# Hybrid decoder block: work of the state-space branch moved to GpSimd, its taps and gate laid out another way, loads reordered

## The diff under test

- The product x * norm1_g goes from VectorE to GpSimd (`xg`), and VectorE only scales by the row's factor (`xn`).
- The four `CAi` tables are made on GpSimd, in eight pieces (`pt`), and VectorE keeps the `CAr` ones.
- The angles of CS (`cc`) go from the end of the front phase on VectorE to GpSimd at the start of the main phase, and their sine (`rot`) goes to the main phase with them. The first `r1` and the end of the first bisection wait for them.
- The sums ahead of the scan (`r2`) and behind it (`bk`) go to GpSimd, and VectorE keeps the products and the scan.
- The taps KR and M00 are stored group first, so that the 128 taps of a group are contiguous. The eight copies from KR into M00 now have pieces of at most 256 bytes.
- The gate works by blocks of 512 tokens, writes contiguous tokens, and each block is stored once its four tiles are done.
- Loads: the small state-space inputs go ahead of the first x tile, Wq and Wkv follow the first and third product on GpSimd, and of the eight front conversions the first two wait for x tiles 12 and 15 and the others come between later steps. The planner spaces the main phase's conversions by 6 us each.

```diff
-        add("DVE", "xn", ("xn", tt), 1.6, [("st", tt)], prio=1, ring="XB", freer=("tx", tt))
+        add("DVE", "rn", ("rn", tt), 0.15, [("st", tt)], prio=0)
+        add("POOL", "xg", ("xg", tt), 2.6, [("st", tt)], prio=0)
+        add("DVE", "xn", ("xn", tt), 0.65, [("xg", tt), ("rn", tt)], prio=0, ring="XB", freer=("tx", tt))
...
-    for i in range(4):
-        af = [("m1", 7), ("wt", 7), ("kk", 7), ("km", 15)] if i == 0 else []
-        add("DVE", "cs", ("cc", i), [2.1, 2.1, 4.1, 4.0][i], af, prio=1)
-    add("ACT", "tab", ("rot", 0), 5.0, [("cc", 3)], prio=1)
+    add("POOL", "wl", ("wl", 0), 0.8, [("xg", 0)], prio=0.5)
+    add("POOL", "wl", ("wl", 1), 0.8, [("xg", 2)], prio=0.5)
+    add("POOL", "rho", ("rho", 0), 2.2, [("exk", 0)], prio=3)
+    for i in range(8):
+        add("POOL", "pt", ("pt", i), 4.4, [("ch", 9)], prio=2)
+    for i in range(N_CONV_A):
+        add("POOL", "cv", ("cv", i), 0.8, [("xn", [12, 15][i])] if i < 2 else [("km", 2 * i)], prio=1)
...
+    for i in range(6):
+        add("POOL", "cc", ("cc", i), [4.8, 2.5, 2.5, 4.8, 2.5, 4.8][i], [], prio=0.3)
+    add("ACT", "rot", ("rot", 0), 5.5, [("cc", 5)], prio=0.3)
     for n in range(8):
         add("PE", "stm", ("stm", n), 1.9, [], prio=0.6, ring="PR", freer=("r1", n))
-        add("DVE", "s5", ("r1", n), 1.45, [("stm", n)], prio=0.6, ring="PP", freer=("bk", n))
-        add("DVE", "s5", ("r2", n), 0.8, [], prio=0.6)
-        add("DVE", "s5", ("scn", n), 1.25, [], prio=0.6)
-        add("DVE", "s5", ("bk", n), 2.0, [], prio=0.6)
+        add("DVE", "s5", ("r1", n), 1.45, [("stm", n), ("rot", 0)], prio=0.6, ring="PP", freer=("bk", n))
+        add("POOL", "s5p", ("r2", n), 1.5, [("r1", n)], prio=0.5)
+        add("DVE", "s5b", ("scn", n), 1.25, [("r2", n)], prio=0.6)
+        add("DVE", "s5b", ("bq", n), 1.35, [], prio=0.6)
+        add("POOL", "s5q", ("bk", n), 1.5, [("bq", n)], prio=0.5)
...
-        add("SP", "spy", ("spy", b), 2.5, [("yo", 15)], prio=0)
+        add("SP", "spy", ("spy", b), 2.5, [("yo", 4 * b + 3)], prio=0)
     for i in range(N_CONV_A, len(CONVS)):
-        add("POOL", "cv", ("cv", i), 0.85, [("cv", i - 1)] if i > N_CONV_A else [], prio=1, apart=0.0 if i > N_CONV_A else 0.0)
+        add("POOL", "cv", ("cv", i), 0.85, [("cv", i - 1)] if i > N_CONV_A else [], prio=1, apart=6.0 if i > N_CONV_A else 0.0)
...
-    M00 = S5_.take([128, 128, 32], BF16)
+    M00 = S5_.take([128, 32, 128], BF16)
...
-                tables(e, q, ("c", q, 1), CTr, CTi, CAi, ALU.subtract, PWN, PK[:, 1], 17)
-                yield
-
-        def tables(e, q, key, V0, V1, out, op, P0, P1, k1):
-            sl = slice(4 * q, 4 * q + 4)
+
+        def tables(e, sl, key, done, ta, tb, V0, V1, out, op, P0, P1, k1):
...
-                    e.scalar_tensor_tensor(out=xnb[tt % 3], in0=xbuf[tt % 3], scalar=rs1[:, tt:tt + 1], in1=g1b, op0=ALU.mult, op1=ALU.mult).then_inc(xn.sem, xn.up(tt))
+                    e.tensor_scalar(out=xnb[tt % 3], in0=xbuf[tt % 3], scalar1=rs1[:, tt:tt + 1], scalar2=None, op0=ALU.mult).then_inc(xn.sem, xn.up(tt))
...
-                    kr = KR[:, :, g0:g0 + 8].rearrange("p t (q g2) -> p g2 q t", g2=2)[:, n % 2]
+                    kr = KR[:, g0:g0 + 8, :].rearrange("p (q g2) t -> p g2 q t", g2=2)[:, n % 2]
...
-                else:
-                    n = st[1]
-                    if n == 0:
-                        e.wait_ge(m1_mm.sem, m1_mm.at(7))
-                        e.wait_ge(w_tr.sem, w_tr.at(7))
-                        e.wait_ge(k_mm.sem, k_mm.at(7))
-                        i = e.tensor_tensor(out=CS[:, 0], in0=TK.unsqueeze(2).to_broadcast([128, 16, 128]), in1=IOK.unsqueeze(1).to_broadcast([128, 16, 128]), op=ALU.mult)
-                    elif n == 1:
-                        i = e.tensor_scalar(out=CS[:, 1], in0=CS[:, 0], scalar1=0.25, scalar2=None, op0=ALU.add)
-                    elif n == 2:
-                        e.wait_ge(kv_mm.sem, kv_mm.at(15))
-                        for b in range(4):
-                            e.wait_ge(sxn[b].sem, 16)
-                        i = e.tensor_scalar(out=KTMP, in0=CS, scalar1=MAGIC, scalar2=MAGIC, op0=ALU.add, op1=ALU.subtract)
-                    else:
-                        i = e.tensor_tensor(out=CS, in0=CS, in1=KTMP, op=ALU.subtract)
-                    i.then_inc(ch.sem, ch.up("rot" if n == 3 else None))
-                    e.wait_ge(ch.sem, ch.n)
...
-            e.dma_start(out=Wq, in_=w_in_part(W_Q, [128, 8, 512])).then_inc(wq_in.sem, 16)
-            e.dma_start(out=Wkv, in_=w_in_part(W_KV, [128, 8, 452])).then_inc(wkv_in.sem, 16)
...
-            for i, tt in ((0, 4), (1, 6), (2, 8), (3, 10), (4, 12), (5, 14)):
-                e.wait_ge(xn.sem, xn.at(tt))
-                conv(e, i)
...
+                if kind == "xg":
+                    tt = st[1]
+                    if tt == 0:
+                        e.wait_ge(g1_in.sem, 16)
+                    e.wait_ge(sqs.sem, sqs.at(("sq", tt)))
+                    e.tensor_tensor(out=xbuf[tt % 3], in0=xbuf[tt % 3], in1=g1b, op=ALU.mult).then_inc(xg.sem, xg.up(tt))
+                elif kind == "wl":
+                    if st[1] == 0:
+                        e.dma_start(out=Wq, in_=w_in_part(W_Q, [128, 8, 512])).then_inc(wq_in.sem, 16)
+                    else:
+                        e.dma_start(out=Wkv, in_=w_in_part(W_KV, [128, 8, 452])).then_inc(wkv_in.sem, 16)
+                elif kind == "rho":
+                    e.wait_ge(ac.sem, ac.at("exk"))
+                    e.tensor_copy(out=RHO, in_=RHO1.unsqueeze(2).to_broadcast([128, 16, 128])).then_inc(po.sem, po.up("rho"))
+                    e.wait_ge(po.sem, po.at("rho"))
+                    e.memset(RHO[:, :, 0:1], 0.0).then_inc(po.sem, po.up())
+                elif kind == "pt":
+                    n = st[1]
+                    if n == 0:
+                        e.wait_ge(ch.sem, ch.at("pw"))
+                        e.wait_ge(c_in.sem, 32)
+                    tables(e, slice(2 * n, 2 * n + 2), n, pt_r, Tc, Td, CTr, CTi, CAi, ALU.subtract, PWN, PK[:, 1], 17)
+                elif kind == "cv":
+                    conv(e, st[1])
+                elif kind == "z":
+                    e.wait_ge(us_mm.sem, us_mm.at((3, 3)))
+                    e.memset(M00, 0.0).then_inc(po.sem, po.up("m00"))
...
-            load_x(0)
             e.dma_start(out=AR, in_=A_re).then_inc(lam_in.sem, 16)
             e.dma_start(out=AI, in_=A_im).then_inc(lam_in.sem, 16)
             for g2 in range(2):
                 e.dma_start(out=LDT[64 * g2:64 * g2 + 64, :], in_=bass.AP(log_dt.tensor, 16 * g2, [[0, 64], [1, 16]])).then_inc(lam_in.sem, 16)
+            load_x(0)
...
-                    e.dma_start(out=M00[16 * i8:16 * i8 + 16, 16 * i8:128, :], in_=KR[:, 0:128 - 16 * i8, :]).then_inc(m0_in.sem, 16)
+                    e.dma_start(out=M00[16 * i8:16 * i8 + 16, :, 16 * i8:128], in_=KR[:, :, 0:128 - 16 * i8]).then_inc(m0_in.sem, 16)
...
-                            e.matmul(o_, lhsT=M00[:, :, g], rhs=U2[:, hj, g, :], start=True, stop=False)
+                            e.matmul(o_, lhsT=M00[:, g, :], rhs=U2[:, hj, g, :], start=True, stop=False)
...
-                        i = e.matmul(bank(st), lhsT=Wglu[:, kc, tsl(oc)], rhs=ygT[:, kc, 4 * jq:4 * jq + 4, :].rearrange("p j m -> p (j m)"), start=(kc == 0), stop=(kc == 3))
+                        i = e.matmul(bank(st), lhsT=Wglu[:, kc, tsl(oc)], rhs=ygT[:, kc, :, 32 * b:32 * b + 32], start=(kc == 0), stop=(kc == 3))
...
+                elif kind == "rot":
+                    e.wait_ge(cc.sem, cc.at(5))
+                    e.activation(out=CS, in_=CS, func=AF.Sin, scale=TWO_PI_DOWN).then_inc(cs_ok.sem, cs_ok.up("rot"))
...
+                    if n == 0:
+                        e.wait_ge(cs_ok.sem, cs_ok.at("rot"))
...
-                    e.scalar_tensor_tensor(out=ysT[:, oc, :].rearrange("p (m j) -> p j m", j=16)[:, 4 * jq:4 * jq + 4, :], in0=gbuf(("gs", n)).rearrange("p (j m) -> p j m", j=4), scalar=1.0,
-                                           in1=ygT[:, oc, 4 * jq:4 * jq + 4, :], op0=ALU.add, op1=ALU.mult).then_inc(ysd.sem, ysd.up(n))
+                    e.scalar_tensor_tensor(out=ysT[:, oc, csl(b)].rearrange("p (m j) -> p m j", j=16), in0=gbuf(("gs", n)).rearrange("p (j m) -> p m j", j=16), scalar=1.0,
+                                           in1=ygT[:, oc, :, 32 * b:32 * b + 32].rearrange("p j m -> p m j"), op0=ALU.add, op1=ALU.mult).then_inc(ysd.sem, ysd.up(n))
...
+                    if k == 0:
+                        e.wait_ge(cc.sem, cc.at(5))
...
+                elif st[0] == "cc":
+                    n = st[1]
+                    if n == 0:
+                        e.iota(IOKI, pattern=[[1, 128]], base=0, channel_multiplier=0).then_inc(iok.sem, iok.up("i"))
+                        e.wait_ge(iok.sem, iok.at("i"))
+                        e.tensor_copy(out=IOK, in_=IOKI).then_inc(iok.sem, iok.up("f"))
+                        e.wait_ge(iok.sem, iok.at("f"))
```

(79 more changed lines are left out.)

66 lines of the change are left out of this document (23 added, 43 removed).

## What the kernel has to compute

```python
h = _rms(x, norm1_g)
u, q, k, v, qi, ki, wi, gates = split(h @ w_in)
# state-space branch: 32 groups of 16 channels, 64 complex states each
abar = exp(A * dt)                       # complex, by powers and angles
s[t] = abar * s[t-1] + coef * (B @ u[t]) # complex scan over 2048 tokens
y = Re(C @ s) + D_skip * u
y = gelu(y); y_ssm = y * sigmoid(y @ w_glu + b_glu)
# sparse attention: index scores, the best 256 keys of each query, softmax
y_att = dsa(q, k, v, qi, ki, wi)
x = x + (sigmoid(g_ssm) * (y_ssm @ w_proj_ssm) + sigmoid(g_att) * (y_att @ w_proj_attn)) @ w_out
x = x + (silu(h2 @ w_gate) * (h2 @ w_up)) @ w_down      # h2 = _rms(x, norm2_g)
```

## The kernel as it stood

| | us |
|---|---|
| time, median of 3 runs | 1522.77 (1521.52 to 1523.15) |
| the profiled execution, its own time | 1531.85 |
| its span on the slowest core | 1530.3 |
| PE busy | 1177.9 (77%) |
| VectorE (DVE) busy | 994.7 (65%) |
| ScalarE (ACT) busy | 816.3 (53%) |
| GpSimd (POOL) busy | 274.3 (18%) |

### One profiled run, no edit

One profiled execution on the slowest core, in us unless ns is written; L12 is line 12 of the kernel. 1 busy time (PEld: TensorE's weight loads), 2 busy tenths in 40 slices (PEclk: granted clock), 3 DMA queues, 4 the chain that ended last, 5 costly groups with the idle time before them and its releaser, 6 DMA issues.

```text
span 1530.3 us, 24340 instructions; the slowest of 8 cores (1499.0 to 1530.3 us)
## 1 busy us (share of the span) xinstructions
PE 1177.9 (77%) x6902; PEld 534.5 (35%) x6902; DVE 994.7 (65%) x1572; ACT 816.3 (53%) x1248; POOL 274.3 (18%) x1056
## 2 busy tenths in 40 slices
PE   0645774436848869979977998875987899997999
PEld 0322442213413324423323443322433344443444
DVE  2746878597696778877888788878777721133211
ACT  2543353436635677667658865886788444023110
POOL 1000010453132312322311222223111000000000
PEclk9876897555767969989988998986998899998999
DMA  8797032999994403423622232331221223492321
GB/s 175 157 155 144 13 80 38 105 131 107 127 183 165 171 32 116 141 84 118 209 99 87 87 140 104 108 138 45 97 100 60 110 84 110 139 352 100 138 97 55
DMA packets 48579, 179.77 MB, mean 117 GB/s; under 512 B 5760, under 2 KB 18320, under 8 KB 37872
## 3 DMA queue, kind: packets, MB, share of 16 engines
q1 hardware_dynamic: 39712, 148.98, 29.3%
q0 software_dynamic: 8736, 29.24, 15.8%
HBM read 189.02 MB, written 43.52 MB: 152 GB/s over the span
## 4 chain that ended last, share of the span: by engine, by line
PE 41%; issue 12%; DVE 11%; ACT 10%; POOL 4%; DMA 2%; DVEq 0%; ACTq 0%; POOLq 0%; SPq 0%
PE psall L1522 15%; PE psall L1536 7%; PE psall L1491 6%; PE psall L1406 4%; ACT arena L1570 4%; DVE arena L1787 3%; PE psall L1502 3%; ACT arena L1587 2%; PE psall L1403 2%; PE psall L1418 2%; DVE arena L1771 1%; DMA arena<-qi_scratch 1%; ACT arena L1558 1%; DVE arena L1804 1%; POOL arena L1909 1%
## 5 line engine op out<-in xcount | busy, mean ns | idle before, releaser
L1570 ACT ACTIVATE arena<-arena 128x768 uint8<-128x768 f32 (+6 forms) x224 | 303.8, 1356 | 132.4 <-POOL arena L1910 125.0
L1787 DVE TENSOR_SCALAR_CACHE_REDUCE arena<-arena 128x640 uint8<-128x640 f32 (+6 forms) x224 | 314.5, 1408 | 78.3 <-POOL arena L1910 74.8
L1522 PE MATMUL psall<-arena 128*128 128x512 bf16 x1408 | 319.9, 383 | 3.9 <-ACT arena L1644 2.7
L1522 PEld LDWEIGHTS psall<-arena 128*128 128x128 bf16 x1408 | 136.9, 99 | 171.8 <-issue 15.0
L1587 ACT ACTIVATE arena<-psall 128x1024 bf16<-128x1024 f32 x136 | 138.5, 1019 | 102.8 <-PE psall L1406 102.5
L1491 PE MATMUL psall<-arena 128*128 128x512 bf16 x768 | 182.3, 396 | 8.3 <-DVE arena L1826 6.6
L1536 PE MATMUL psall<-arena 128*128 128x512 bf16 x704 | 162.6, 384 | 4.2 <-DMA arena<-wd_scratch 3.2
L1908 POOL TENSOR_SCALAR arena<-arena 128x2 int32<-128x2 f32 x210 | 53.4, 254 | 507.8 <-DVE arena L1787 351.9
L1865 DVE TENSOR_TENSOR arena<-arena,psall 128x512 bf16<-128x512 f32 x88 | 59.9, 685 | 89.1 <-PE psall L1522 75.7
L1491 PEld LDWEIGHTS psall<-arena 128*128 128x128 bf16 x768 | 76.5, 101 | 107.5 <-issue 27.6
L1418 PE MATMUL psall<-arena 128*128 128x65 bf16 x1088 | 61.8, 205 | 58.6 <-ACT arena L1587 58.3
(11 more groups left out here) (242 smaller groups left out, 1668.1 us busy)
## 6 DMA issues: line engine op xcount, KB each, us to landing
arena<-wgu_scratch SPq DMA_DIRECT2D x44, 1024.0 KB, 4.9
arena<-wm_scratch SPq DMA_DIRECT2D x32, 768.0 KB, 6.5
arena<-x SPq DMA_DIRECT2D x32, 512.0 KB, 6.8
arena<-wd_scratch SPq DMA_DIRECT2D x16, 1024.0 KB, 5.5
arena<-wo_scratch SPq DMA_DIRECT2D x8, 1024.0 KB, 5.4
y<-arena SPq DMA_DIRECT2D x32, 256.0 KB, 2.5
arena<-wd_scratch SPq DMA_DIRECT2D x8, 768.0 KB, 4.7
wgu_scratch<-w_ffn_gate POOLq DMA_DIRECT2D x5, 1024.0 KB, 64.8
```

What stands on the lines that cost most here:

```text
L1522: i = e.matmul(bank(st), lhsT=w[:, kc, :], rhs=XB[:, kc, :], start=(kc == 0), stop=(kc == 7))
L1570: e.activation(out=jk[:, 0:width(qt)], in_=isc[qt], func=AF.Sign, bias=bias, accum_out=CNT[:, k, 1:2]).then_inc(ca.sem, ca.up((k, j)))
L1787: e.tensor_scalar(out=jk[:, 0:width(qt)], in0=isc[qt], scalar1=thr, scalar2=float(KSEL - width(PAIR[k][1])), op0=ALU.is_ge, op1=ALU.add, a ...
```

## Forecast, written ahead of the run

The prediction took conversions crowding the x loads, then VectorE, to bound the front phase, and a chain of waits through the gate's products the main phase; 1522.8 - 50 (front phase) - 15 (main phase) = 1458 us, range 1410 to 1502.

## Measured

The kernel now needs 2.8% more time.

The changed kernel takes 1566.89 us (median, 1559.84 to 1570.27) against 1522.96 us for the kernel before on the same chip: a ratio of 1.0282, with a 95% interval of 1.0255 to 1.0309. It is 44 us slower where 65 us less were forecast. The two profiled executions differ by 28.0 us (1558.3 against 1530.3 us of span), since the one of before was among the slower of its kernel and the one of after is its fastest. Ratios leave executions out that were disturbed as a whole, and microseconds worked out from a ratio are by the 1523 us of before.

A forecast was written before the change was run, and what follows sets the result against it.

The forecast's parts named there:

- a gain of 15: Main phase: of a net 22 us gained, about 15 should reach the end, later blocks being largely bound by TensorE.
- the conversions to crowd the x loads: Front phase, 50 to 100 us: moving six conversions out of the loading time should end loading about 30 us earlier.
- 15 us of tables: Front phase: VectorE loses four tables of three passes of 1.2 us per four state pairs, some 15 us.
- half of the norm's 20.5 us: Front phase: VectorE loses about half of the 20.5 us it spent on the norm.
- The cast of the taps: Front phase: VectorE loses some 12 of the 17.3 us of strided casts, which took 2.2 us for 448 elements.
- the angles and sine out of the serial end: End of the front phase: the angle passes and their sine leave its serial end, about 15 us.
- the front-phase term: Front phase: its gains, which partly overlap, together make it 50 us shorter.
- The gate's product: Main phase: 16 products fall from 2.5 to about 0.8 us each with contiguous output, taking 27 us from a chain of waits.
- The angles and sums on GpSimd: Main phase: sums free about 15 us of VectorE; angles delay state steps and share GpSimd with the bisection, 20 us back.
- strongest way to a slower kernel: Both phases: GpSimd becomes the limit, M00 copies lengthen the front phase's end; about 1535 us, slower given chance 0.06.

## Review

### Why the prediction was wrong

The prediction had the kernel 65 us faster, and it was 44 us slower. The main cause of the slower kernel is a wait that the change builds. The gate of the state-space branch works by blocks and its first block is stored early, and TensorE's fixed list has the first merge product, which needs that block, ahead of scores and attention. The store is issued at 421.67 us into the weight conversions, lands after 48.87 us, TensorE waits 41.8 us, and from 443 to 479 us nothing runs on any compute engine of the slowest core. The whole change measured 1.0282 times the kernel before. With the conversions cut to a sixteenth the store took 4.1 us and the ratio was 0.9974; with the merge only planned 45 us later it was 1.0045. The second cause, of nearly the same size, is the work that went to GpSimd in the main phase, the angle passes and the sums around the scans: with it back on VectorE the ratio is 1.0066. With both mended, what is left of the change is 2.3% faster than before (0.9768, interval 0.9697 to 0.9840).

By the medians of the eight cores of the profiled executions, the front phase won 18 us where 50 were forecast, a miss of 32 us, and everything behind it lost 65 us where a gain of 15 was forecast, a miss of 80 us.

Point by point:

- The prediction took the conversions to crowd the x loads and expected loading to end 30 us earlier. The loads did land sooner (median 6.1 us against 19.8), but the last x tile was normalised later: at 146.4 us against 133.2 on the two slowest cores, and at 144.9 against 116.3 by the medians of the cores. This step failed because DMA no longer set the pace (0.35 busy from 50 to 100 us, against 0.97). The product put on GpSimd took 2.58 us a tile, GpSimd was busy 41.8 of 46 us from 100 us on with that product and the tables, and VectorE 40.3. The lists of both put table pieces ahead of tiles: GpSimd made tables from 98.6 us and then three products in a row from 114.2 us, and the next x load was issued only at 119.5 us, 18 us after the one before it. The last tile's product was done at 135.8 us, and its norm stood behind VectorE's own tables until 146.4 us. This is read from the trace; no run changed the front phase alone.
- VectorE was to lose 15 us of tables and half of the norm's 20.5 us. It lost neither: the 36 large table passes that it kept took 57.7 us, where 48 had taken 58.6, and the norm rose to 26.9 us. The norm took 0.74 us at its shortest and 2.94 us at its longest, and a table pass that had taken 1.22 us averaged 1.75, beside a busy GpSimd. This step priced a move by the rows of an engine that worked alone. The cast of the taps (17.3 to 4.8 us) and the angles and sine out of the serial end came as forecast. So the front-phase term was oversized: it was put at 50 us and measured 18 us by the medians of the cores (30 us between the two slowest).
- The gate's product was put at 0.8 us and took 1.07, against 2.52 before. The mechanism was right, and the 16 products took 16.0 us in place of 35.0. It was not what set the time, since what the gate won was lost at the next DMA.
- The angles and sums on GpSimd were to cost 20 us. They cost 33 us (the whole change against the run with both on VectorE), or 42 us where the merge is planned late in both (1.0045 against 0.9768), and lengthened the first bisection by 44 us, from 101.7 to 145.8. The term was undersized: the angle passes took 32.4 us on GpSimd against 10.6 on VectorE, and the bisection needs an update from GpSimd once per round, which stood behind them. The prediction named this as its strongest way to a slower kernel, with 1535 us. With the wait cut from 41.8 to 12.9 us and this work still on GpSimd the kernel measured 1.0045, which is 1530 us. That the numbers meet is in part luck: this way also counted on the copies into M00 taking longer, and they took 3.8 us (median) against 3.6, and the gain in the front phase that it started from was too large.
- The store by blocks was not priced at all. The prediction took the gate's end to be on the path and let the gain pass through to the next stage. It did not ask into which DMA traffic an earlier store would fall, nor what the new order puts behind it in TensorE's list. This is the missing term, 36 us by the run with the merge planned later and 47 us by the run with few conversions.

The Trainium skill, SBUF — State Buffer, section Who interferes with whom, says that VectorE and GpSimd share a pair of ports under an exclusive lock: a VectorE operation with two inputs in SBUF and a GpSimd operation that reads SBUF exclude each other, and the later one waits for the whole of the other. The trace agrees with the blocking: a 128x128 operation of VectorE with two tensors as inputs took 4.57 us beside a GpSimd pass of 7.10 us, and 0.29 us elsewhere. It does not agree on the length. The operation of 4.57 us ended at 258.1 us and the pass at 260.6. Another VectorE operation, 0.75 us elsewhere, took 4.81 us beside a GpSimd pass of 4.50 us and just as long beside one of 7.29 us. So the waits here were about 4 us, and shorter than the longer passes, as far as GpSimd's spans can be trusted.

The Trainium skill, GPSIMD Engine Reference, section Elementwise — side-by-side cycle accounting, states 4497 ns for a float32 `tensor_tensor` over 2048 elements on GpSimd and 2293 ns on VectorE. The traces agree with both, at 4498 ns for the subtraction of the angle passes on GpSimd and 2.29 us on VectorE; the product with broadcast inputs took 3.61 us on GpSimd.

### What to carry to other kernels

When a change makes a result earlier, look at the transfer that carries it on: which queue is busy at the new time, how large the other queue's packets are, and what the engine that waits for it has behind that wait in its fixed list. A slow transfer costs little if its consumer has other work ahead of it: here that gave back 36 us, by one number in the planner. Before a stage gain is read off one core, look at the other seven: here the slowest core alone overstated it by 12 us. Before work goes from VectorE to GpSimd, price it on both engines: here the same angle passes took three times as long, stretched VectorE's own operations, and stood in the list of the engine that a serial chain needed every round.

### What the runs showed of the hardware

- On GpSimd a float32 pass over 2048 elements with one scalar took 5.39 us and with two scalars 7.10 to 7.29 us, more than a pass over two tensors (3.61 to 4.50 us). VectorE took 1.23 us for either scalar pass.
- A bf16 output with 32 bytes from element to element cost VectorE 2.52 us for 512 elements. With the output contiguous and both inputs strided instead, by 128 and 256 bytes, it cost 1.07 us. Copies of 448 elements out of PSUM fell from 2.21 to 0.61 us when their output went from 64 bytes between elements to contiguous runs of 112 elements. In the product the stride was dearer on the output than on the inputs.
- While both DMA queues had work they moved 773 and 770 packets in 50 us, although one queue's packets were 6.8 KB on average and the other's 1.2 KB. A 512 KB store, with a second one behind it in its queue, took 48.87 us, and 4.1 us (median) with the other queue's data cut to a sixteenth.
- With all compute engines idle from 443 to 479 us TensorE's granted clock was 0.50, the 1.2 GHz level. It was also 0.51 over the 146 us to the end of the first bisection, with TensorE busy 57 of them.
